# A decoder layer on eight cores: TensorE takes the attention's steps in pairs

### What does this kernel compute?

```python
h = rmsnorm(x, norm_w)
(h_a, b_a, c_a, z_a, q, k_c, v_c, k_s, v_s, k_w, v_w, g_nsa, z_b, g_mix) = split(h @ w_in)
y_a = short_conv_mixer(h_a, b_a, c_a, z_a, conv_w, conv_b) @ w_proj_a
# 16 heads of 64 in 4 groups with one K and V each; three softmax branches per head:
#   c: compressed keys (127 blocks), s: the 8 best blocks of 64 keys, w: a window of 512 keys
o_b = nsa_attention(q, k_c, v_c, k_s, v_s, k_w, v_w, sigmoid(g_nsa), ...)
y_b = (o_b * silu(z_b)) @ w_proj_b
g = sigmoid(g_mix)
x = x + (g[:, :, 0] * y_a + g[:, :, 1] * y_b) @ w_out
out = rmsnorm(x, final_norm_w)
```

### What was edited?

TensorE's order becomes: the scores of an even step and of the odd step behind it, then the dense parts of both, then the values of the two steps of the pair before. As the values of step n - 3 now come behind the scores of odd step n, which write the same bank as the scores of step n - 3, a wait for the exponential of step n - 3 is put ahead of those scores. No other engine's code changes.

```diff
@@ pe_attention
+            if s.n % 2 and s.n >= 3:
+
+                tensor.wait_ge(s_exp, s.n - 2)
             pe_scores(s)
-            for _ in range(QUOTA[s.n]):
-                next(dense)
-            if s.n >= 2:
-                pe_pv(STEPS[s.n - 2])
+            if s.n % 2:
+                for _ in range(QUOTA[s.n - 1] + QUOTA[s.n]):
+                    next(dense)
+                if s.n >= 3:
+                    pe_pv(STEPS[s.n - 3])
+                    pe_pv(STEPS[s.n - 2])
         pe_pv(STEPS[-2])
         pe_pv(STEPS[-1])
```

### What does the profiler show before the change?

One profiled execution on the slowest core, in us unless ns is written; L12 is line 12 of the kernel. 1 busy time (PEld: TensorE's weight loads), 2 busy tenths in 40 slices (PEclk: granted clock), 3 DMA queues, 4 the chain that ended last, 5 costly groups with the idle time before them and its releaser, 6 DMA issues.

```text
span 1198.2 us, 28432 instructions; the slowest of 8 cores (1193.9 to 1198.2 us)
## 1 busy us (share of the span) xinstructions
PE 1116.8 (93%) x9864; PEld 649.3 (54%) x9864; DVE 551.5 (46%) x1196; ACT 714.5 (60%) x1336; POOL 321.7 (27%) x349
## 2 busy tenths in 40 slices
PE   2798899999999999999999999999989999999995
PEld 1347566665666665666666565566544444444442
DVE  2534555544456454455453546655432223434344
ACT  4862677777766777767777765677761113332432
POOL 3311152152361612174505056162226000000000
PEclk9899899999999999999999999999999999999997
DMA  9985330006210400452040009240039931241224
GB/s 234 188 89 54 30 36 21 6 21 59 43 33 25 39 24 6 45 64 26 21 53 9 11 20 139 35 46 20 10 108 185 178 85 36 71 141 36 71 71 158
DMA packets 117782, 76.18 MB, mean 64 GB/s; under 512 B 63117, under 2 KB 110989, under 8 KB 117645
## 3 DMA queue, kind: packets, MB, share of 16 engines
q0 software_dynamic: 88656, 27.42, 24.1%
q1 hardware_dynamic: 28989, 46.95, 13.2%
HBM read 84.98 MB, written 16.78 MB: 85 GB/s over the span
## 4 chain that ended last, share of the span: by engine, by line
PE 80%; DMA 5%; ACT 5%; issue 4%; DVE 4%; POOL 1%; SPq 1%; DVEq 0%; ACTq 0%; POOLq 0%
PE psb L466 18%; PE psb L631 14%; PE psb L542 14%; PE psb L419 9%; PE psb L568 8%; PE psb L440 4%; DMA s_wt<-wpa 4%; PE psb L605 4%; PE psb L428 2%; PE psb L545 2%; DMA s_xt<-x 1%; PE psb L532 1%; PE psb L562 1%; ACT s_Pb L729 1%; PE psb L547 1%
## 5 line engine op out<-in xcount | busy, mean ns | idle before, releaser
L729 ACT ACTIVATE s_Pb<-psb 128x512 bf16<-128x512 f32 (+1 forms) x864 | 461.6, 578 | 183.7 <-PE psb L545 99.0
L466 PE MATMUL psb<-s_hT,s_wc 128*128 128x512 bf16 x1024 | 263.5, 380 | 7.0 <-DVE s_Q L804 2.2
L568 PEld LDWEIGHTS psb<-s_V,s_Pb 128*128 128x128 bf16 x3296 | 196.3, 98 | 126.1 <-issue 16.4
L568 PE MATMUL psb<-s_V,s_Pb 128*128 128x65 bf16 x3296 | 241.2, 193 | 5.6 <-ACT s_Pb L729 4.0
L542 PE MATMUL psb<-s_Q,s_KS 128*128 128x512 bf16 (+3 forms) x640 | 207.3, 348 | 1.7 <-DVE s_Q L804 1.7
L1038 POOL TENSOR_TENSOR s_prod<-s_O_st,s_coef 128x768 f32<-128x768 f32 x64 | 96.0, 1501 | 324.9 <-DVE s_coef L903 324.9
L419 PE MATMUL psb<-s_hT,s_wa 128*128 128x512 bf16 x512 | 132.5, 395 | 17.4 <-ACT s_hT L659 16.1
L466 PEld LDWEIGHTS psb<-s_hT,s_wc 128*128 128x128 bf16 x1024 | 94.6, 98 | 94.8 <-issue 12.5
L631 PE MATMUL psb<-s_hT,s_wt 128*128 128x512 bf16 x512 | 123.9, 386 | 4.3 <-DVE s_O_st L892 2.2
L542 PE MATMUL psb<-s_Q,s_KW 96*128 96x512 bf16 x448 | 118.4, 302 | 2.5 <-DVE s_V L800 2.5
L892 DVE COPY s_O_st<-psb 128x260 f32<-128x260 f32 x128 | 54.5, 426 | 135.2 <-PE psb L568 127.3
(11 more groups left out here) (124 smaller groups left out, 1466.4 us busy)
## 6 DMA issues: line engine op xcount, KB each, us to landing
s_xt<-x SPq DMA_DIRECT2D x16, 512.0 KB, 17.9
s_wc<-w_in POOLq DMA_DIRECT2D x32, 256.0 KB, 9.5
s_xr<-x SPq DMA_DIRECT2D x16, 512.0 KB, 5.3
out<-s_os SPq DMA_DIRECT2D x16, 512.0 KB, 3.8
s_wa<-w_in POOLq DMA_DIRECT2D x10, 512.0 KB, 9.1
scr_a<-s_oas SPq DMA_DIRECT2D x32, 128.0 KB, 1.8
scr_b<-s_obs SPq DMA_DIRECT2D x16, 256.0 KB, 2.2
s_wt<-w_in POOLq DMA_DIRECT2D x8, 512.0 KB, 22.3
```

The source lines that it names most:

```text
L466: mm = tensor.matmul(bank[:, :], wc[s][:, k, :], hT[:, k, tcols(j.b)], start=(k == 0), stop=(k == 7))
L568: mm = tensor.matmul(acc[:, i * 65:(i + 1) * 65], P[:, at:at + 128], V2s[s.g % 2][:, p.kt, vb, :], start=(s.first and p.off == 0 and i == ...
L729: scalar.activation(P[:, 0:s.width], bank[:, 0:s.width], AF.Exp).then_inc(s_exp, 1)
```

### How long did it take before?

| | us |
|---|---|
| median of three runs | 1201.06 (1200.64 to 1201.33) |
| the profiled execution: its time | 1199.28 |
| its span on the slowest core (of 1193.9 to 1198.2) | 1198.2 |
| TensorE busy | 1116.8 (93%) |
| ScalarE busy | 714.5 (60%) |
| VectorE busy | 551.5 (46%) |
| GpSimd busy | 321.7 (27%) |

### What did the forecast say?

The prediction took TensorE, busy nearly all of the attention at full granted clock, to bound the kernel. It summed +5 us and -3 us to +2 us, about 1203 us, 8 times in 10 between 1195 and 1212 us.

### Faster or slower?

Run time stayed within half a per cent, up by 0.45%.

The changed kernel took 1206.24 us (median of five runs) against 1200.82 us before: a ratio of 1.0045, 95% interval 1.003 to 1.006. It is slower by about 5.4 us. Some runs of these kernels fall in a slower state, with one die at a lower clock (here one of the five, at 1337.37 us); the ratios, the range of the other four (1204.91 to 1207.24 us, median 1205.87 us) and all medians of the experiments leave them out. The attention lost more than the whole kernel: from the first scores to the last values it took 771.7 us before and 779.2 us after, on the slowest core of one execution each.

The account below looks back on a forecast made before the run.

Parts of the forecast that it names:

- Values wait less: TensorE's value matmuls in the attention: coming later behind their scores, they lose 3 us of waits for exponentials.
- The new wait for the score bank: Odd steps' scores need the bank of three steps earlier; ScalarE late by 0.1 us on average, 54 times: 5 us added.
- Fewer passages from one kind of matmul to another are worth nothing: TensorE's reordered matmuls: start-to-start times are the same whether the next is of the same kind or not; counted as nothing.
- The rival of the prediction: Attention: later values also hide ScalarE's and VectorE's dense-ring lateness, the new wait hardly binds; about 1195 us; chance of faster 0.27.

### Why was the prediction right in its sign and wrong in its main cause?

The changed kernel was 5.4 us slower; the forecast was 2 us slower, with a range that holds the measured time. The sign came out in part by luck: both terms of the sum, 3 us off and 5 us on, were much too small, and the dense read-outs, which decided the outcome, were not in the sum.

**The main cause: dense read-outs that came later.** In pairs, TensorE issues a step's values behind the dense parts of two steps (by the quotas 412 of the 464 pairs have dense parts in one of their steps, 27 in both and 25 in none). VectorE's program was left as it was, with accumulators standing ahead of dense read-outs, so it waits for those values while a finished dense bank lies unread, and TensorE then waits for that bank. TensorE's gaps in front of dense matmuls grew from 13.4 to 18.5 us (starts, mean of eight cores), and one wait grew from 1.6 to 3.9 us. When ScalarE and VectorE took the dense read-outs ahead of those accumulators, the paired kernel went from 0.45% above the kernel before to 0.28% below it (1196.2 us, beside 1198.9 us on the same chip), and its attention from 777.3 to 767.4 us; the attention of the unpaired kernel with the same move in its own order went from 770.0 to 766.0 us. So pairs cost the attention 7.3 us with the old order and 1.4 us with the new one: 5.9 of the 7.3 us come through the order of read-outs. Of these, 4.0 us arise at one place, about 720 us into the span, where that long wait stands and where the granted clock fell to half for longer (see the last section); the rest is spread over the attention. Which part is ScalarE's and which VectorE's was not separated; in the changed kernel TensorE's idle time in front of dense matmuls rose from 6.2 to 12.2 us where VectorE ended it and fell from 3.0 to 0.6 us where a read-out of ScalarE did. The Trainium skill, "TensorE: Matmul & The Clock Gate" (the table at its head), calls the queues of ScalarE and VectorE strictly first in, first out; the trace agrees, as VectorE sat idle for 3.79 us at an accumulator's copy and read the dense bank behind it 1.62 us after TensorE had gone on to the next one, instead of 0.34 us with the read-outs in order.

**"Values wait less": right, but three and a half times too small.** The prediction took 3 us away; TensorE's gaps ahead of values fell by 10.6 us, from 12.7 to 2.1 (by 10.1 us on the six cores with a complete trace). The step that failed was reading the size from the view of waits, which gave 4.0 and 2.8 us. That view counts idle time behind the modelled ends of matmuls and so hides the first 0.17 us or so of a wait: for odd scores that started 0.26 us after a 128-column matmul, instead of 0.05 to 0.06, it has 0.04 us of idle time, too little to be listed.

**"The new wait for the score bank": right in place and mechanism, three times too small.** The prediction gave 54 x 0.1 = 5 us; odd scores waited 15.6 us more than before (13.6 us on the six cores), 0.29 us after each of 24 pairs without dense parts and 0.14 us after each of 37 with one group of short transposes. It set the distance of 0.66 us between two uses of a bank against exponentials of 0.54 us each with too little lateness of ScalarE. The two errors went against each other: waits for exponentials of both kinds rose by 5.0 us (15.6 less 10.6; 3.6 us on the six cores), where 2 us had been put.

**But that 5 us was not the loss.** With the odd scores moved behind the dense parts, their gaps fell from 16.0 to 4.5 us and the time was 1205.3 us, still 4 us above the kernel before beside it, because dense gaps grew from 18.5 to 28.8 us. With the read-outs in order, the same move gave 2.4 us (1196.2 to 1193.8), as values then waited 13.8 us where scores had waited 17.2. A wait that is taken away gives time only up to the next wait behind it.

**"Fewer passages from one kind of matmul to another are worth nothing": right to about 1 us.** The prediction read 30 ns per value matmul and 215 ns per 512 columns whatever came next. Gaps under 20 ns, to which that reading applies, are indeed equal (24.8 and 24.7 us). Gaps over 20 ns with no wait in front of them fell from 16.5 to 11.9 us in pairs (and from 15.4 to 11.6 us with the read-outs in order), but most of that is no gain: on the six cores with a complete trace they fell by 3.6 us while like gaps behind a wait that was already over rose by 2.3 us, so that 1.3 us are left (13.7 to 12.4 us). In the kernel before, all 12.2 us of the first sort stood where one kind of matmul follows another, about 94 ns at 130 of 2,317 such places; the other places showed next to none. Why these gaps exist was not tested. The 215 ns agrees with the Trainium skill, "TensorE: Matmul & The Clock Gate" (Wait — 56ns, not 53.3ns?), which gives 215.7 ns from start to start for 512 columns back to back.

**The rival of the prediction, that later values also hide VectorE's lateness in the dense ring (1195 us), was the wrong way round:** the later values made VectorE late. That term, which decided the outcome, stood in the prediction only as a hope for the other side.

### What carries over to other kernels?

When one engine's order is changed, write down the order in which the others' programs wait for it: a queue that runs in order turns a later result into lateness for everything behind it, even for work whose input is long there. Read waits from start to start where matmuls are short, as idle time by modelled ends loses the small ones, and here these were about half. And before a wait is priced, look for the wait that stands behind it; taking 11.5 us of bank waits away gave about 1 us while dense banks were read late.

### What was not expected of the hardware?

The 3.91 us that TensorE stood idle for `zsil`, the read-out of a dense bank, cost more than its own length. Windows of the changed kernel around it (us; busy us of TensorE, weight loads, VectorE, ScalarE, GpSimd; granted clock; DMA share; GB/s):

```profile
721.40:725.10 3.70, 0.00 (x0) 0.00 (x0) 3.18 (x12) 0.77 (x3) 3.70 (x5) 0.98 1.04 86
725.10:728.60 3.50, 3.43 (x14) 1.23 (x15) 0.90 (x5) 0.13 (x1) 3.14 (x4) 0.50 1.25 95
728.60:735.00 6.40, 6.40 (x40) 3.28 (x39) 2.90 (x8) 2.86 (x6) 0.00 (x0) 0.75 1.37 143
```

And of the kernel before, which stood idle for 1.57 us at the same place; in the 6.6 us behind this window its clock was at 1.00:

```profile
722.00:725.40 3.40, 3.40 (x17) 1.45 (x16) 1.18 (x3) 1.19 (x2) 3.40 (x5) 0.51 1.37 111
```

Behind the wait the granted clock was at half (the level of 1.2 GHz), and four dense matmuls took 1.80 us from start to the next start (725.17 to 726.97) instead of 0.86 us (715.21 to 716.07). In the changed kernel this lasted 6.8 us (to 731.7 us in these windows), in the kernel before 3.4 us, on all eight cores of either. As TensorE was busy throughout, the longer stretch is worth about 1.7 us by an estimate from these rows (half of the further 3.4 us), so part of what the late read-outs cost is clock. With the read-outs ahead of the accumulators the half clock at this place lasted 3.4 us in the unpaired kernel and did not come at all in the paired one, again on all eight cores, though TensorE stood idle there for 1.61 us (slowest core). So the length of this idle time alone does not tell whether the clock falls; what does was not tested, and each of these kernels was traced in one execution.
